# Shift and scale weights in four quarter-of-channels blocks, each ahead of its value rows

### What does this kernel compute?

```python
mod = (silu(c) @ w_ada + b_ada)           # 6 x 1024: sh_m, sc_m, g_m, sh_f, sc_f, g_f
h = rms_norm(x, norm_mix_g) * (1 + sc_m) + sh_m
z = h @ w_in                              # sc_x | sc_B | sc_C | u | v | gate_A | gate_B, 1024 columns each
y_a = sc_b * causal_dwconv3(sc_c * sc_x, conv_w)
y_b = gelu(u) * spatial_gate(layer_norm(gelu(v), ln_v_g))
x = x + g_m * ((sigmoid(gate_a) * y_a + sigmoid(gate_b) * y_b) @ w_out)
h = rms_norm(x, norm_ffn_g) * (1 + sc_f) + sh_f
x = x + g_f * moe_ffn(h, ...)             # each expert: clamped SwiGLU, w_gate_up 1024x2048, w_down 1024x1024
out = rms_norm(x, final_norm_g)
```

### What was edited?

The four blocks of the first third become blocks of 256 channels, each with its shift and its scale columns (pieces of 256 columns, 1 KB, instead of 512 columns, 2 KB). The order of the loads puts the half of a value unit ahead of or behind each block, the four groups are computed in turn, with one row copy and one turning for each group instead of two for each half. ACT squares x before it takes silu(c). The blocks (1,3), (2,0), (2,1) and (2,2) are weighed one step m sooner; the first closing sum comes one step sooner (11 for 12), the second one step later (23 for 22).

```diff
-        (("ada", 0, 0), R0), (("ada", 0, 1), R1), (("in", V_, 0), R2), (("ada", 0, 2), ASIDE_SPARE), (("ada", 0, 3), ASIDE_M), (("in", V_, 1), R3),
+        (("ada", 0, 0), R0), (("in", V_, 0), R2), (("ada", 0, 1), R1), (("ada", 0, 2), ASIDE_SPARE), (("in", V_, 1), R3), (("ada", 0, 3), ASIDE_M),
...
-    WEIGH_AT = {1: (1, 0), 4: (1, 1), 7: (1, 2), 10: (1, 3), 13: (2, 0), 16: (2, 1), 18: (2, 2), 20: (2, 3)}
-    SUM_AT = {12: 1, 22: 2}
+    WEIGH_AT = {1: (1, 0), 4: (1, 1), 7: (1, 2), 9: (1, 3), 12: (2, 0), 15: (2, 1), 17: (2, 2), 20: (2, 3)}
+    SUM_AT = {11: 1, 23: 2}
...
-                    src = w_ada[0].rearrange("(k p) n -> p k n", p=P)[:, :, c0:c0 + HALF]
-                    dst = raw_slot(n).rearrange("p (k n) -> p k n", k=KT)
+                    src = w_ada[0].rearrange("(k p) (i n) -> p k i n", p=P, n=D)[:, :, 0:2, GW * h:GW * h + GW]
+                    dst = raw_slot(n).rearrange("p (k i n) -> p k i n", k=KT, i=2)
...
                     sp.dma_start(dst[:, 0:2, :], src[:, 0:2, :]).then_inc(s_first[h], 16)
-                    sp.dma_start(dst[:, 2:4, :], src[:, 2:4, :]).then_inc(landed(n)[0], 16)
-                elif n == unit_no[("ada", 0, 1)]:
-                    sp.dma_start(dst[:, 0:4, :], src[:, 0:4, :]).then_inc(s_ada_top, 16)
-                    sp.dma_start(dst[:, 4:8, :], src[:, 4:8, :]).then_inc(landed(n)[0], 16)
+                    rest = (dst[:, 2:4, :], src[:, 2:4, :], landed(n)[0])
+                elif kind == "ada" and s == 0:
+                    for i in range(2):
+                        sp.dma_start(dst[:, :, i, :], src[:, :, i, :]).then_inc(s_group[h], 16)
+                    if h % 2 == 1:
+                        to, of, of_rest = rest
+                        sp.dma_start(to, of).then_inc(of_rest, 16)
...
+            act.wait_ge(s_x, 16)
+            for a in range(TA):
+                A(junk[a], x_sb[:, a, :], ACT.Square, accum_out=stat[:, SS + a:SS + a + 1]).then_inc(x_sq, 1)
             act.wait_ge(cols_ready, 1)
             A(cT, cols[:, 4 * KT:5 * KT], ACT.Silu).then_inc(silu_done, 1)
...
+            for g in range(GROUPS):
+                piece_high(2 * g)
+                tokens_high(2 * g)
+                tokens_high(2 * g + 1)
+                piece_high(2 * g + 1)
...
+            for g in range(GROUPS):
+                k0 = 2 * g
+                ks = slice(k0, k0 + 2)
+                dve.wait_ge(ada_used, g + 1)
+                if g > 0:
+                    dve.wait_ge(modT_done, g)
+                V.tensor_copy(mod[:, 0, :], first_bank(g)[:, :]).then_inc(part_row, 1)
...
+                dve.wait_ge(modT_done, g + 1)
+                step(V.tensor_tensor(shm[:, ks], first_bank(g)[:, 0:2], cols[:, 5 * KT + k0:5 * KT + k0 + 2], ALU.add))
+                step(V.tensor_tensor(scm[:, ks], first_bank(g)[:, 2:4], cols[:, ks], ALU.mult))
+                V.tensor_tensor(scm[:, ks], scm[:, ks], cols[:, 6 * KT + k0:6 * KT + k0 + 2], ALU.add).then_inc(scale_ready, 1)
...
+            modulation(0)
+            turn_tokens(0)
+            turn_sums(0)
+            turn_tokens(1).then_inc(xnT_done, 1)
...
-            v_high(0)
-            v_high(1)
-            v_low(0)
-            v_high(2)
-            modulation(1, 0)
-            v_high(3)
-            turn_sums(1, 0)
-            modulation(1, 1)
-            v_low(1, (0,))
-            turn_sums(1, 1)
-            v_low(1, (1,))
-            v_high(4)
-            v_high(5)
-            v_low(2)
-            v_high(6)
-            v_high(7)
-            v_low(3)
+            for g in range(GROUPS):
+                v_high(2 * g)
+                v_high(2 * g + 1)
+                if g < GROUPS - 1:
+                    modulation(g + 1)
+                v_low(g)
+                if g < GROUPS - 1:
+                    turn_sums(g + 1)
```

More of the change, by code:

```diff
@@ L63, in hybrid_trunk @@
     PARTS = 2
+    GROUPS = 4
+    GW = D // GROUPS
     R0, R1, R2, R3, ASIDE_SPARE, ASIDE_M = range(6)
     homes = [
-        (("ada", 0, 0), R0), (("ada", 0, 1), R1), (("in", V_, 0), R2), (("ada", 0, 2), ASIDE_SPARE), (("ada", 0, 3), ASIDE_M), (("in", V_, 1), R3),
+        (("ada", 0, 0), R0), (("in", V_, 0), R2), (("ada", 0, 1), R1), (("ada", 0, 2), ASIDE_SPARE), (("in", V_, 1), R3), (("ada", 0, 3), ASIDE_M),
         (("in", SC_C, 0), R0), (("in", SC_X, 0), ASIDE_SPARE), (("in", SC_B, 0), R1), (("ada", 1, 0), ASIDE_M), (("in", GATE_A, 0), R2), (("ada", 1, 1), R0),
@@ L250, in hybrid_trunk @@
         ranks = B[4][:, 0:3 * E]
-        s_x = sem("s_x"); s_rows = sem("s_rows"); s_bada_rest = sem("s_bada_rest"); s_first = [sem(f"s_first{c}") for c in range(PARTS)]; s_ada_top = sem("s_ada_top"); s_gffn = sem("s_gffn")
+        s_x = sem("s_x"); s_rows = sem("s_rows"); s_bada_rest = sem("s_bada_rest"); s_first = [sem(f"s_first{c}") for c in range(PARTS)]; s_group = [sem(f"s_group{g}") for g in range(GROUPS)]; s_gffn = sem("s_gffn")
         s_ws = sem("s_ws"); s_bs = sem("s_bs"); s_lng = s_rw = sem("s_rw")
@@ L336, in landed @@
         def landed(n):
-            return s_slot[home(n)], 16 * len([m for m in range(n + 1) if home(m) == home(n)])
+            return s_slot[home(n)], 16 * len([m for m in range(n + 1) if home(m) == home(n) and units[m][:2] != ("ada", 0)])
         def in_section(j):
@@ L355, in set_free, with first_bank @@
                 eng.wait_ge(mix_part, 1)
-        def first_bank(part, g):
-            return B[(4 if part == 0 else 0) + g]
+        def first_bank(g):
+            return B[g - 1] if g > 0 else B[4]
         def in_raw(q):
@@ L393, in _ @@
                 if kind == "ada" and s == 0:
-                    side, kind_of = h // 2, h % 2
-                    c0 = D * kind_of + HALF * side
-                    src = w_ada[0].rearrange("(k p) n -> p k n", p=P)[:, :, c0:c0 + HALF]
-                    dst = raw_slot(n).rearrange("p (k n) -> p k n", k=KT)
+                    src = w_ada[0].rearrange("(k p) (i n) -> p k i n", p=P, n=D)[:, :, 0:2, GW * h:GW * h + GW]
+                    dst = raw_slot(n).rearrange("p (k i n) -> p k i n", k=KT, i=2)
                 elif kind == "ada":
@@ L570, in _ @@
             act.dma_start(rows[7 * KT:8 * KT, :], ln_v_g[0].rearrange("(k p) -> k p", p=P)).then_inc(s_rows, 16)
-            act.wait_ge(cols_ready, 1)
-            A(cT, cols[:, 4 * KT:5 * KT], ACT.Silu).then_inc(silu_done, 1)
             act.wait_ge(s_x, 16)
@@ L575, in _ @@
                 A(junk[a], x_sb[:, a, :], ACT.Square, accum_out=stat[:, SS + a:SS + a + 1]).then_inc(x_sq, 1)
+            act.wait_ge(cols_ready, 1)
+            A(cT, cols[:, 4 * KT:5 * KT], ACT.Silu).then_inc(silu_done, 1)
             act.wait_ge(x_var, 1)
@@ L591, in tokens_high @@
                 act.wait_ge(xnT_done, 1)
-                act.wait_ge(scale_ready, k // 4 + 1)
+                act.wait_ge(scale_ready, k // 2 + 1)
                 A(hh[:, k, :], B[k // 2][:, T * (k % 2):T * (k % 2) + T], ACT.Identity,
                   scale=scm[:, k:k + 1], bias=shm[:, k:k + 1]).then_inc(hh_ready, 1)
[L596 to L605, removed]
+            for g in range(GROUPS):
[3 more added lines that the diff above has]
+                piece_high(2 * g + 1)
             piece_high(V_ALL)
@@ L786, in tokens_low @@
                 V.tensor_tensor(two_of(hl, p), two_of(hf, p), two_of(hh, p).bitcast(f32), ALU.subtract).then_inc(hl_ready, 1)
[L788 to L796, removed]
-                    V.memset(cond[:, 0, :], 1.0).then_inc(ones_ready, 1)
[L798 to L802, removed]
+            for g in range(GROUPS):
[5 more added lines that the diff above has]
+                V.tensor_copy(mod[:, 0, :], first_bank(g)[:, :]).then_inc(part_row, 1)
+                if g == GROUPS - 1:
+                    V.memset(cond[:, 0, :], 1.0).then_inc(ones_ready, 1)
+                dve.wait_ge(modT_done, g + 1)
+                step(V.tensor_tensor(shm[:, ks], first_bank(g)[:, 0:2], cols[:, 5 * KT + k0:5 * KT + k0 + 2], ALU.add))
+                step(V.tensor_tensor(scm[:, ks], first_bank(g)[:, 2:4], cols[:, ks], ALU.mult))
+                V.tensor_tensor(scm[:, ks], scm[:, ks], cols[:, 6 * KT + k0:6 * KT + k0 + 2], ALU.add).then_inc(scale_ready, 1)
+                dve.wait_ge(scale_ready, g + 1)
                 piece_low(k0)
@@ L806, in _ @@
                 piece_low(k0 + 1)
[L807 to L812, removed]
+                tokens_low(g)
             def weigh(i, q):
@@ L1138, in _, with modulation, turn_sums, turn_tokens @@
             TR(B[6][:, 0:8 * KT], rows, ident[0:8 * KT, 0:8 * KT]).then_inc(rowsT_done, 1)
-            def modulation(part, g):
-                if part + g == 0:
+            def modulation(g):
+                if g == 0:
                     pe.wait_ge(cond_ready, 1)
[L1144 to L1148, removed]
-                else:
-                    arrived(n)
-                w = raw_slot(n).rearrange("p (k n) -> p k n", k=KT)
+                else:
+                    pe.wait_ge(hT_dve, 2 * g)
```

(22 more changed lines are left out.)

### What does the profiler show before the change?

How to read it: one execution, slowest core, us unless ns; L and a number is a source line. 1 busy time by engine, 2 the same in 40 slices (tenths; PEclk the granted TensorE clock), 3 DMA queues, 4 the chain that set the end, 5 groups by cost and what they waited for, 6 DMA issues and landing times.

```text
span 1146.4 us, 24547 instructions
## 1 busy us (share of the span) xinstructions
PE 966.4 (84%) x10075; PEld 545.1 (48%) x10076; DVE 355.5 (31%) x803; ACT 244.3 (21%) x365; POOL 8.0 (1%) x28
## 2 busy tenths in 40 slices
PE   7999998998997976988889898898876876876775
PEld 6799997753443432444444444444332432332332
DVE  3688888661221211222122121221211211211112
ACT  3634433530111110111011111111100100110112
POOL 0010000000000000000000000000000000000000
PEclk9999999999999998999999999999898998999998
DMA  9999788999999999999999999999999999999996
GB/s 358 397 353 354 274 310 305 431 390 430 426 429 428 429 425 429 428 430 426 428 426 430 426 431 426 429 429 427 428 426 429 429 428 425 429 428 429 425 426 281
DMA packets 56013, 466.78 MB, mean 407 GB/s; under 512 B 5172, under 2 KB 6260, under 8 KB 27316
## 3 DMA queue, kind: packets, MB, share of 16 engines
q1 hardware_dynamic: 55728, 466.12, 98.1%
q10 hardware_dynamic: 260, 0.30, 0.1%
HBM read 465.35 MB, written 1.05 MB: 407 GB/s over the span
## 4 chain that ended last, share of the span: by engine, by line
PE 49%; DMA 37%; issue 5%; DVE 4%; SPq 3%; ACT 1%; PEld 0%; another core or an unknown queue 0%; PEldq 0%; POOL 0%; POOLq 0%; ACTq 0%; DVEq 0%
PE B L1439 26%; DMA trio<-in_w_down_dram 18%; DMA W<-in_w_down_dram 14%; PE B L1126 9%; DMA W<-in_w_gate_up_dram 4%; PE B L1461 3%; PE B L1450 3%; SPq L439 2%; PE B L1385 2%; DMA raw<-in_w_ada_dram 2%; PE B L1202 1%; PE B L1391 1%; SPq L443 1%; DVE spare L827 1%; DVE spare L826 1%
## 5 line engine op out<-in xcount | busy, mean ns | idle before, releaser
L1439 PE MATMUL B<-W,trio 128*32 128x512 f32 (+1 forms) x4784 | 459.3, 527 | 60.4 <-DMA W<-in_w_gate_up_dram 43.6
L1439 PEld LDWEIGHTS B<-W,trio 128*32 128x32 f32 x4784 | 182.7, 112 | 291.7 <-issue 153.5
L694 ACT ACTIVATE EW<-EW 128x256 f32<-128x256 f32 x46 | 19.2, 416 | 677.9 <-DVE EW L1058 677.9
L1058 DVE TENSOR_SCALAR EW<-B 128x256 f32<-128x256 f32 x46 | 19.5, 424 | 448.7 <-PE B L1439 448.7
L1450 PE MATMUL B<-b_gu,trio 128*32 128x256 f32 x736 | 56.4, 416 | 66.7 <-issue 55.2
L1126 PE MATMUL B<-hh,wh 128*128 128x256 f32 x384 | 109.5, 285 | 0.0
L1126 PE MATMUL B<-hl,wh 128*128 128x256 f32 x384 | 108.9, 284 | 0.0
L1126 PE MATMUL B<-hh,wl 128*128 128x256 f32 x384 | 108.9, 284 | 0.0
L1126 PEld LDWEIGHTS B<-hh,wh 128*128 128x128 f32 x384 | 74.1, 193 | 2.5 <-issue 2.5
L1461 PE MATMUL B<-EW,trio 32*128 32x256 f32 x752 | 67.2, 426 | 8.7 <-PE B L1461 7.8
L587 ACT ACTIVATE wh<-raw 128x2048 fp32r<-128x2048 f32 (+1 forms) x32 | 54.1, 1703 | 94.6 <-PE B L1126 76.9
(11 more groups left out here) (250 smaller groups left out, 705.0 us busy)
## 6 DMA issues: line engine op xcount, KB each, us to landing
W<-in_w_gate_up_dram SPq DMA_DIRECT2D x112, 2048.0 KB, 32.4
W<-in_w_down_dram SPq DMA_DIRECT2D x48, 2048.0 KB, 37.4
spare<-in_w_gate_up_dram SPq DMA_DIRECT2D x16, 2048.0 KB, 36.2
trio<-in_w_down_dram SPq DMA_DIRECT2D x15, 2048.0 KB, 40.5
raw<-in_w_in_dram SPq DMA_DIRECT2D x10, 2048.0 KB, 13.4
raw<-in_w_ada_dram SPq DMA_DIRECT2D x8, 2048.0 KB, 9.5
raw<-in_w_in_dram SPq DMA_DIRECT2D x4, 1024.0 KB, 15.8
W<-in_w_ada_dram SPq DMA_DIRECT2D x2, 2048.0 KB, 21.6
```

Source lines behind the costliest of these rows:

```text
L694: A(sg, gs, ACT.Sigmoid, scale=ALPHA).then_inc(sig_ready, 1)
L1058: V.tensor_scalar(halves(gs), paired(GU[:, 0:QC]), LIMIT, None, ALU.min).then_inc(gmin_ready, 1)
L1439: t = M(o, src[:, k % KQ, CAP * (k // KQ):CAP * (k // KQ) + CAP], w, start=(first and k == 0), stop=(k == KT - 1))
```

### What were the times without the change?

| what | value |
|---|---|
| time, median of 3 runs | 1151.72 us (1149.38 to 1151.96) |
| the profiled execution: its time | 1148.13 us |
| the profiled execution: its span | 1146.4 us |
| PE / DVE / ACT busy | 966.4 / 355.5 / 244.3 us |
| bytes moved by DMA | 466.78 MB, mean 407 GB/s |

### What was expected?

The prediction took DMA as the bound from about 200 us. Gains of 3 us (value rows) and 4.8 us (closing sum), 7.8 us less 2 us, gave 1151.7 - 5.8, so 1146 us; range 1140 to 1153 us in 8 of 10 cases.

### Faster or slower?

Run time went up by 1.1%.

| | before | after |
|---|---|---|
| median | 1151.81 us (1149.38 to 1151.96, 4 runs) | 1163.84 us (1162.82 to 1164.83, 4 runs) |
| ratio, 95% interval | | 1.0109 [1.0092, 1.0127] |
| the profiled execution: its time, its span | 1148.13 us, 1146.4 us | 1164.83 us, 1163.1 us |
| last load that the mixer releases (trio, 12th expert unit) issued at | 238.32 us | 251.54 us |

The kernel became 12.0 us slower by the medians.

A forecast was written before the change was run, and what follows sets the result against it.

The forecast's parts named there:

- DMA is the bound from about 200 us: Whole kernel: DMA runs at about 428 GB/s from there, so ending the mixer sooner starts that stream sooner.
- weighing one step sooner issues the next loads about 5 us sooner: End of the mixer: sooner loads were to spare VectorE its 2.9 and 2.3 us waits for the last two weighed blocks.
- the 4.8 us wait of PE for the closing sum: End of the mixer: PE's wait for VectorE's gating was to vanish, gaining 4.8 us.
- the value rows end near 48 instead of 51 us: Front of the mixer: last block at about 36 us, products from 42, end near 48, gaining 3 us.
- 1 KB pieces are the strongest way to slower, 1165 us: Block loads: if 1 KB takes as long as 2 KB, 8.4 MB take 43 instead of 21.5 us; slower overall 0.13.
- The 2 us set aside for them: Taken off the 7.8 us gain for twice as many 1 KB pieces and for expert slots opening no sooner.

### Why was the prediction wrong?

The main cause of the slowdown is that the two late blocks (2,1) and (2,2) are weighed one step sooner while the order of the loads stayed. With only this late part of the change (the new places of the weighing and of the closing sums) put into the kernel before, it took 1159.6 us beside 1150.4 (+0.91%); with these two moves taken back and the rest of the late part kept, 1146.4 us; and with all of them kept but the load of each following block put ahead of that of a half of `w_out`, 1144.8 us beside 1150.1. The second cause is TensorE's order in the new front (the four quarter blocks with their loads and their value rows): with the front alone changed the kernel took 1154.3 us (+0.39%), and with each block's product also moved between two high products and its turning ahead of the low ones 1149.8 us, level with before (1150.1).

- **That DMA is the bound from about 200 us and the mixer's end sets the time.** Right. In the profiled executions of the changed kernel and of six variants of it and of the kernel before, the bytes not moved by 300 us, at 428 GB/s, give the difference in span to 0.3 us.
- **That weighing one step sooner issues the next loads about 5 us sooner.** This is the step that failed most. VectorE weighs block (2,1) and then splits the piece of `w_in` that frees the slot for a half of `w_out`; before, the split came first. SyncE issues in order, and that half stands ahead of block (2,2). So the weighing (4.7 us) now delays the half (with the late part alone it was issued at 163.24 instead of 158.05 us, and DMA stood idle meanwhile), and the block, though its own slot was free from 160.9 us on, waits behind it: it was issued at 163.66 us, no sooner than before (163.43), but together with 2 MiB of `w_out`, and it could be used after 13.7 us instead of 8.9. VectorE then stood 17.4 us for two blocks instead of 5.2, its next split came late, and so the second pair was delayed too. The prediction read the waits on VectorE's row and never followed the loads back to the queue that issues them. The Trainium skill ("DMA: Bandwidth & Descriptors", section "Queues, rings and completion order") says that each DMA engine takes the descriptors of a ring in order; the trace agrees: of such a pair in the changed kernel the first landed after 9.2 us and the second after 13.7.
- **That the 4.8 us wait of PE for the closing sum goes.** In the change it fell only to 3.3 us, and a wait of 6.4 us for the late split piece came on top. The mechanism itself was sound: with the two moves taken back the wait is gone, TensorE is busy for 4.8 us more between 120 and 200 us, and the kernel is 4.1 us faster (1146.35 for 1150.41).
- **That the value rows end near 48 instead of 51 us.** They ended at 57.6. The prediction took the arrival of the last block (36 us) plus turning plus a quarter of the products. But TensorE never waited for that block; it reached it only at 45.8 us through its own queue. Of the 28.6 us from the first to the last value product before, nearly all was work; the new order starts them 3.4 us sooner and puts one more block product and turning (2.8 us) between them, so an estimate from these rows is 50.4 us (18.97 + 28.6 + 2.8) without any new wait. On top came three exposed waits of 1.3 us, since each turning was the last thing ahead of the products that need it, and in the profiled execution two stretches at the lower clock, 3.2 us more of product time (the `v_high` products took 20.8 us instead of 17.6). TensorE's order is shown as a cause: with the turnings moved the waits are gone and the front ends its value rows at 51.2 us. That execution had no stretch at the lower clock among its value products either, so what the waits and what the clock cost in the kernel's time is not divided; one execution of the same front had two such stretches, another one.
- **That 1 KB pieces are the strongest way to slower, 1165 us.** The size came close to the measured 1163.8, but by another way: the pieces alone took 1151.2 us beside 1150.4 (1.0010 [0.9999, 1.0020]). While only pieces of blocks were moving, 1 KB pieces ran at 349 GB/s and 2 KB pieces at 387, 10% less and far from half. The 2 us set aside for them was about right in the front (with the pieces alone the value rows ended 1.8 us later) and not the point.

### What carries over to other kernels?

Before moving a consumer of a loaded buffer ahead of other work on its engine, write down the issuing queue's order: a load waits for its own slot and for every load ahead of it, and delaying the slot of an earlier one delays all. Where a stage is a queue of one engine that is already busy, its end is its start plus its work, and an earlier arrival of data moves nothing; count what is put between first and last product, and put something between a short dependent chain and its user. Where DMA bounds the rest, compare two kernels by the bytes moved by a fixed time: here that gave the difference in span to 0.3 us, where the waits of the engines could not simply be added.

### What did the runs show of the hardware?

The granted clock of TensorE fell to the lower of its two levels (1.2 instead of 2.4 GHz) within a stretch in which it was busy, and not in the same places each time. Windows of 1 us of the changed kernel (columns as in the windows of the result: busy PE, PEld, DVE, ACT, POOL, then the granted clock, the share of DMA and its rate); the first idle time, 1.3 us, ends at 28.91 us:

```profile
28.00:29.00 1.00, 0.09 (x1) 0.09 (x1) 0.93 (x3) 0.70 (x2) 0.00 (x0) 1.00 1.10 390
29.00:30.00 1.00, 1.00 (x5) 0.84 (x6) 1.00 (x3) 1.00 (x2) 0.00 (x0) 1.00 1.05 415
30.00:31.00 1.00, 1.00 (x4) 0.81 (x3) 1.00 (x2) 0.27 (x1) 0.00 (x0) 0.51 0.97 380
...
33.00:34.00 1.00, 1.00 (x5) 0.82 (x4) 0.00 (x0) 1.00 (x1) 0.00 (x0) 0.78 1.11 349
```

The clock is 1.00 before the idle time and for about 1 us behind it, then 0.50 until about 33.4 us. The same front, with the weighing and the sums as before, shows one such stretch among its value products, after the first of three equal idle times, and none after the other two; in the execution of the changed kernel there are two (in the second the clock is already down when the products begin at 40.42 us), and a further one from 13 to 16 us, begun about 1 us behind an idle time of 2.7 us. The Trainium skill ("TensorE: Matmul & The Clock Gate", section "Part 1: The HAM clock gate (the "warmup" mystery)") ties the level to how busy the engine has been; the falls behind an idle time of 1.3 us agree with that, and no run here settles why equal idle times are followed by a fall only at times.

Smaller pieces of DMA moved at a somewhat lower rate: 349 GB/s with nearly all packets of 1 KB (24 to 33 us, 3.14 MB in 3112 packets), 387 GB/s with packets of 2 KB (22 to 30 us, 3.10 MB in 1524 packets).

A load of 2 MiB issued right behind another took longer: 13.7 us from issue to use (with the late part alone), 8.9 us where the other had gone out 5.4 us sooner (before), and 7.5 us where it went out ahead of the other.
